# Storing the scaled one-hots of a gate table with the expert index innermost

## The diff under test

`OB` keeps its size. Inside a buffer the 64 (or 32) values of one token, one for each expert index e, become neighbours; before, the 8 tokens of one e were neighbours and a token's values lay 16 bytes apart. `build` reads accordingly. `e2`, the unscaled one-hot, keeps its layout with the token innermost, so the two scaling operations now read it in steps of 16 bytes, write in order, and read the gate with the expert index as the broadcast, innermost dimension. `OA` and all counts are unchanged.

```diff
@@ build, on TensorE
-                    ob = OB[:, p % 2, :, 0:width * PIECE].rearrange("p j (e t) -> p j e t", e=width)
+                    ob = OB[:, p % 2, :, 0:width * PIECE].rearrange("p j (t e) -> p j t e", e=width)
                     for t in range(PIECE):
                         for j in range(2):
-                            ins = mm(ps[:, bank, width * t:width * t + width], OA[:, p % 2, :, t], ob[:, j, :, t],
+                            ins = mm(ps[:, bank, width * t:width * t + width], OA[:, p % 2, :, t], ob[:, j, t, :],
                                      start=(j == 0), stop=(j == 1))
                     ins.then_inc(sem("g_ps"), 1)
@@ one_hots, on VectorE
-                    ob = OB[:, p % 2, :, 0:width * PIECE].rearrange("p j (e t) -> p j e t", e=width)
+                    ob = OB[:, p % 2, :, 0:width * PIECE].rearrange("p j (t e) -> p j t e", e=width)
                     e2 = E2[:, 0:width * PIECE].rearrange("p (e t) -> p e t", e=width)
...
                     dve.wait_ge(sem("e2_ready"), at["e2_ready"] + p + 1)
-                    tt(ob[:, 0], e2, it(2, width), ALU.mult)
-                    tt(ob[:, 1], e2, it(3, width), ALU.mult).then_inc(sem("oh_ready"), 1)
+                    ev = e2.rearrange("p e t -> p t e")
+                    for j in range(2):
+                        ins = tt(ob[:, j], ev, IT16[:, 2 + j, col:col + PIECE].unsqueeze(2).to_broadcast([P, PIECE, width]),
+                                 ALU.mult)
+                    ins.then_inc(sem("oh_ready"), 1)
```

## The program it belongs to

```python
def peer_ffn(h, w_q, sub_k1, sub_k2, u_tab, v_tab):
    ...
    v1, i1 = lax.top_k(s1, PEER_TOPK)
    v2, i2 = lax.top_k(s2, PEER_TOPK)
    ...
    top_s, pos = lax.top_k(cand_s, PEER_TOPK)
    idx = jnp.take_along_axis(cand_i, pos, axis=-1)
    g = jax.nn.softmax(top_s, axis=-1).astype(h.dtype)
    def chunk(args):
        xc, ic, gc = args
        u = jnp.take(u_tab, ic, axis=0)
        act = jax.nn.gelu(jnp.einsum('chkd,cd->chk', u, xc), approximate=False)
        return jnp.einsum('chk,chkd->cd', gc * act, jnp.take(v_tab, ic, axis=0))
```

## Where the time went without the edit

| | us |
|---|---|
| median of 3 runs | 2933.95 |
| lowest, highest | 2921.36, 2942.88 |
| profiled execution, its span | 2944.07, 2942.2 |
| TensorE (PE) busy | 2668.6 (91%) |
| VectorE (DVE) busy | 1974.5 (67%) |
| GpSimd (POOL) busy | 1425.9 (48%) |
| ScalarE (ACT) busy | 851.6 (29%) |
| PE share of the chain that ended last | 67%, of it the build matmuls (line 886) 8% |

### One profiled run, no edit

The page is one execution under the profiler, slowest core; times in us unless marked ns, Lnnn a source line. Parts: engine busy times, 40 slices in busy tenths (PEclk is TensorE's granted clock), DMA queues, the critical chain, the costliest instruction groups (busy, mean ns, idle before and its releaser), DMA issues.

```text
span 2942.2 us, 38986 instructions
## 1 busy us (share of the span) xinstructions
PE 2668.6 (91%) x14882; PEld 1975.3 (67%) x14882; DVE 1974.5 (67%) x3947; ACT 851.6 (29%) x1471; POOL 1425.9 (48%) x840
## 2 busy tenths in 40 slices
PE   6788769988999999999969996999799999999995
PEld 2655559978845577766647665998784456677663
DVE  2446446998657767767663445599875776677666
ACT  2356534442200022222234633354220001222222
POOL 3647545991254434445545803499214443344552
PEclk9899889998999999999979967999899999999998
DMA  6475423774599978889944802377459997788994
GB/s 239 120 162 157 150 65 111 214 240 143 186 395 370 325 276 289 298 316 371 351 147 116 230 8 67 102 203 241 147 161 380 383 322 278 267 312 295 372 359 162
DMA packets 223699, 686.36 MB, mean 233 GB/s; under 512 B 32827, under 2 KB 65995, under 8 KB 223002
## 3 DMA queue, kind: packets, MB, share of 16 engines
q1 hardware_dynamic: 145216, 398.52, 41.2%
q0 software_dynamic: 77728, 284.98, 27.6%
q10 hardware_dynamic: 570, 0.36, 0.0%
HBM read 663.97 MB, written 23.69 MB: 234 GB/s over the span
## 4 chain that ended last, share of the span: by engine, by line
PE 67%; DVE 18%; DMA 9%; POOL 2%; issue 2%; ACT 2%; SPq 0%; ACTq 0%; DVEq 0%; POOLq 0%
PE ps L903 26%; PE ps L886 8%; PE ps L628 8%; PE ps L629 8%; PE ps L630 8%; DMA ring<-in_u 5%; POOL ring_lo L502 2%; DMA ring<-in_v 2%; PE ps L772 2%; DVE arena L1656 2%; PE ps L791 2%; DVE arena L1652 2%; DMA ring<-in_w_mod 1%; DVE ss L1637 1%; DVE arena L1658 1%
## 5 line engine op out<-in xcount | busy, mean ns | idle before, releaser
L903 PE MATMUL ps<-ring,arena 128*128 128x512 f32 x2048 | 934.6, 603 | 13.8 <-DVE arena L1719 10.4
L502 POOL TENSOR_TENSOR ring_lo<-ring,ring_hi 128x1024 fp32r<-128x1024 f32 x268 | 698.1, 2625 | 359.9 <-ACT ring_hi L1021 359.2
L628 PE MATMUL ps<-x_hi,ring_hi 128*128 128x256 f32 (+1 forms) x2304 | 723.9, 314 | 17.0 <-POOL ring_lo L502 8.2
L629 PE MATMUL ps<-x_lo,ring_hi 128*128 128x256 f32 (+1 forms) x2304 | 668.1, 290 | 0.0
L903 PEld LDWEIGHTS ps<-ring,arena 128*128 128x128 f32 x2048 | 380.4, 193 | 427.6 <-issue 407.9
L630 PE MATMUL ps<-x_hi,ring_lo 128*128 128x256 f32 (+1 forms) x2304 | 667.3, 290 | 0.0
L1021 ACT ACTIVATE ring_hi<-ring 128x1024 fp32r<-128x1024 f32 x420 | 442.4, 1057 | 683.7 <-DMA ring<-in_u 546.6
L537 POOL DMA_INDIRECT arena<-in_u_rows,arena x256 | 301.4, 1177 | 562.5 <-DVE arena L1733 530.6
L537 POOL DMA_INDIRECT arena<-in_v,arena x256 | 367.4, 1435 | 421.2 <-DVE arena L1747 327.3
L628 PEld LDWEIGHTS ps<-x_hi,ring_hi 128*128 128x128 f32 x2304 | 444.0, 193 | 54.7 <-issue 38.0
L629 PEld LDWEIGHTS ps<-x_lo,ring_hi 128*128 128x128 f32 x2304 | 444.0, 193 | 28.2 <-issue 28.2
(11 more groups left out here) (210 smaller groups left out, 2648.6 us busy)
## 6 DMA issues: line engine op xcount, KB each, us to landing
ring<-in_u SPq DMA_DIRECT2D x256, 512.0 KB
ring<-in_v SPq DMA_DIRECT2D x256, 512.0 KB
ring<-in_w_mod SPq DMA_DIRECT2D x96, 512.0 KB
ring<-in_w_in SPq DMA_DIRECT2D x36, 512.0 KB
ring<-in_w_q SPq DMA_DIRECT2D x32, 512.0 KB
gelu_half<-arena SPq DMA_DIRECT2D x128, 128.0 KB
arena<-gelu_half SPq DMA_DIRECT2D x128, 128.0 KB
ring<-in_w_out SPq DMA_DIRECT2D x16, 512.0 KB
```

What stands on the lines that cost most here:

```text
L502: pool.tensor_tensor(slot_lo[pos], slot[pos], f32(slot_hi[pos]), ALU.subtract).then_inc(lo_done(pos), 1)
L628: mm(out, x[0], y[0], start=first, stop=False, skip_group_check=check)
L629: mm(out, x[0], y[1], start=False, stop=False, skip_group_check=check)
L903: ins = mm(ps[:, t + 3 * q, :], GL[:, b % GLS, P * t - P:P * t], slot[c % RING][:, 512 * q:512 * q + 512], start=(b == 0), stop=(b == KEYS ...
```

## Expected

The prediction took VectorE to replace TensorE as the bound of the 64-column stage: 32 rounds x 1.8 us = 58 us more, with 32-column stages moving under 10 us either way. It forecast 2990 us, range 2890 to 3025.

## On the chip

Run time went up by 0.77%.

| | before | after |
|---|---|---|
| median of 14 runs each, us | 2934.59 | 2958.68 |
| lowest, highest, us | 2921.36, 2943.37 | 2944.29, 2969.80 |
| ratio to before, 95% interval | | 1.0077, [1.0057, 1.0097] |
| profiled execution, its span, us | 2944.07, 2942.2 | 2961.95, 2960.1 |

The account below looks back on a forecast made before the run.

Parts of the forecast that it names:

- the middle band of the prediction: Whole kernel: time within 1% of before, chance 0.28.
- TensorE's gain: 64-column stage: a build matmul falls from about 123 to about 60 ns, TensorE's round to 4.9 us, 2 us less.
- strongest way to the faster side: VectorE at one value a cycle or better, 32-column builds at 40 ns: 40 us less, 2894 us; faster by over 1%, 0.29.
- The shift of the bound to VectorE: 64-column stage: VectorE pays 1.9 ns a value, four scalings grow by 2.8 us, and VectorE sets a round of 8.6 us.
- 32 rounds x 1.8 us = 58 us more: 64-column stage, 16 rounds in each layer: each round grows by 1.8 us as VectorE sets it, 58 us in all.
- the few us that the prediction left open for the 32-column stages: 32-column builds: TensorE stays busy, VectorE's extra 0.7 us per 4.5 us round just fits; under 10 us either way.

## Afterwards

### Why the prediction was wrong

**The outcome and its main cause.** The kernel went from 2934.6 to 2958.7 us, 24 us or 0.8% slower. The cause is VectorE's reading of the unscaled one-hot in steps of 16 bytes: a scaling of 512 float16 values went from 0.34 to 0.96 us, four of them stand in each round of the 64-column stage (one hidden product and two builds), and VectorE became what fills that stage (122.8 of 123.5 us). With VectorE's part of the change alone the kernel took 2961.4 us, the whole loss; with the same operations reading the one-hot in order it took 2919.8 us, 39 us less than changed, and a scaling 0.60 us. The step alone, with a table read in order in place of the repeated gate value, made a scaling 0.98 us; the repeated value alone made it 0.60 us. So the two costs do not add up: the step by itself gives the whole growth, and taking it away leaves the 0.26 us of the repeated value. The change in time, +0.8%, lies in the middle band of the prediction (within 1%, given 0.28), not in the one it held likeliest (slower by over 1%, 0.43).

**TensorE's gain: right.** The prediction said that a 64-column build matmul falls from some 123 ns (the trace of before gives 3.83 us / 32 = 120 ns) to 60 ns, where the strided weights may hold it. Sixteen of them took 1.17 us after the change, so (1.17 - 0.23) / 15 = 63 ns from start to start with a last record of 0.23 us, and TensorE's part alone brought 46 us (2885.9 us, ratio 0.984, [0.980, 0.987]). That the weights are the next bound was shown by reading them in order too, in one run: sixteen 64-column matmuls fell from 1.17 to 0.64 us, sixteen 32-column ones from 1.09 to 0.56 us. The prediction's strongest way to the faster side needed VectorE at one value a cycle or better and the 32-column builds at 40 ns once their columns are neighbours. Neither came: a scaling took 0.96 us, and these builds moved from 1.14 to 1.09 us only, 1.8 us over both stages with outer products alone. That does not show that their strided columns cost nothing: at 1.9 ns a value 32 columns are 61 ns, an estimate, the same pace at which the strided weights hold them. Weights in order with strided columns was not run.

**The shift of the bound to VectorE: right.** The prediction held it likelier that VectorE pays the same 1.9 ns a value as TensorE, and then sets the round. It sets the round, and the price is close: 0.96 us / 512 = 1.9 ns with the fixed part of the operation, 1.7 ns without it. In the 64-column stage of the trace after VectorE has no gap in the full rounds, and TensorE waits up to 1.9 us for a pair of scalings. The prediction also held that the 32-column stages would absorb the dearer scalings and move by under 10 us: there VectorE went from 108.7 to 127.3 us of work in 138 us, TensorE stayed busy throughout, and the two kinds of stage took 1.8 and 8.0 us less.

**The step that failed: "32 rounds x 1.8 us = 58 us more".** This term, what VectorE's new round adds to the 64-column stages, was mis-sized; they grew by 36.8 us over both layers. Two parts of that can be read from the traces.
- The growth of a scaling was taken as (1.9 - 0.53) ns x 512 = 0.7 us. From start to start a scaling of 512 values went from 0.34 to 0.96 us and one of 256 values from 0.205 to 0.515 us, so a further value costs (0.96 - 0.515) us / 256 = 1.74 ns, and the growth is 0.62 us. Four make 2.5 us, not 2.8, and the full round is 8.24 us, not 8.6: 0.36 us x 32 rounds = 11.5 us too much.
- All 16 rounds of a layer were counted as full. The code makes a low part only for b + 4 < 64, so the last four have none, and VectorE has 1.14 us less to do: they are 7.14 us, 0.35 us over the 6.79 us of before instead of 1.8 us. That is 8 rounds x 1.1 us = 9 us more of the miss. It is the part for which the prediction gave no reason: it took one round with a low part for all 32.
- With both, 24 x (8.24 - 6.79) + 8 x (7.14 - 6.79) = 37.6 us, against the 36.8 us read from the traces.

**The rest of the distance.** From 36.8 us in the stage to 24 us in the medians, 13 us came back elsewhere. The 32-column builds with outer products alone are 1.8 us of it. The stretch of outer products without builds, bound by transfers (DMA share 0.98 and 0.96 before, 1.00 after), took 6.5 us less over both layers. It was as short, 114.5 to 117.7 us a layer, in every kernel measured whose VectorE scales in the new order, also in the two whose 64-column stage ends sooner than before because the one-hot is read in order or in steps of 8 bytes; it took 118.8 to 121.4 us before and with TensorE's part alone. So it does not go with a longer 64-column stage; what shortens it was not tried, and stays open. The last stage's 8.0 us is mostly one long value of before (242.1 us; the other kernels with strided weights lie between 233.2 and 239.2 us), so it is no more than the spread of single profiles. The other 4 us or so are in no stage that the profiles tell apart from that spread. Beyond the few us that the prediction left open for the 32-column stages, none of its terms stood for these 13 us; they took the time further from the 2990 us forecast.

**The granted clock.** TensorE's mean granted clock fell from 0.98 to 0.85 of full speed in the 64-column stage, in which TensorE began to wait. In the changed kernel it stood at 0.50 (1.2 GHz) from 706.6 to 709.1 us, after a wait of 1.64 us, and at 1.00 (2.4 GHz) from 709.3 to 712 us. At the lower level the matmuls of a hidden product start 0.21 us apart instead of 0.12: 24 of them are 5.1 us, an estimate, so with two builds of about 1 us each TensorE's round has some 7.1 us of work, still less than VectorE's 8.24 us. That the clock is not what lengthened the stage is shown too by the kernel that reads the one-hot in order: between 690 and 780 us its clock was 0.89, also below the 1.00 that the kernel before had in these 90 us, and yet the stage took 100.9 and 100.7 us, less than before. What set the stage was VectorE, busy 89.6 of those 90 us in every kernel with the 16-byte step.

**Why a step of 16 bytes and not one of 8.** Two scalings with the one-hot in steps of 8 bytes were recorded with 1.28 us on VectorE, as in order, and with 2.0 us in steps of 16 bytes. The Trainium skill, "Advanced Engine Details and Errata", section "SBUF Cachelines", says that lines are 16 bytes and that at least two accesses have to fall on a line to hide its latency. The runs agree: a step of 8 bytes puts two values on a line, a step of 16 one. The 0.26 us of the repeated gate value is the step from 0.34 us to the 0.60 us that 512 values take with the gate repeated innermost and the rest in order. The Trainium skill, "VectorE: DVE Perf Modes", section "What auto-detection actually checks", asks for a step of one value in every 16-bit tensor for the mode with two results a cycle; the trace agrees, by these 0.60 us against 0.34 us.

### What to carry to other kernels

Here turning a layout round moved the strided read from the engine that reads the buffer to the one that writes it: before doing so, count both engines' work per round, from start to start and not by the lengths of the records, and look up which rounds lack an operation. The reader alone gained 46 us and the writer took it back with more, since it had only 1.05 us to spare in a 6.8 us round and needed 2.5 us. Keep 16-bit values that VectorE reads one after another closer than 16 bytes (8 bytes apart cost nothing more than neighbours here, at the pace that the repeated value sets), and look at the weight side of a matmul too, where values in order were worth 54 us in one run; other steps were not tried there.

### What the runs showed of the hardware that was not expected

- The weights' order counts as much as the columns': sixteen 32-column float16 matmuls take 0.56 us with weight columns from neighbouring values, 1.09 us with 16-byte steps, and 1.14 us with the moving columns strided as well. Sixteen 64-column ones take 0.64 us and 1.17 us, and about 2 us with the moving columns strided as well.
- The cost of a step is not gradual on VectorE: 0.34 us for 512 values with the one-hot in order and the gate in runs of 8 neighbours, 0.60 us with the gate repeated innermost, the same with an 8-byte step in the one-hot besides, 0.96 us with a 16-byte step. Steps between 8 and 16 bytes were not tried.
- With that step in the one-hot, the order of the other operand no longer mattered (0.98 us with a table read in order).
